# Moving the series of the dt tables from VectorE to GpSimd in passes 2 to 4

## The chip, the cores and the metric

The kernel runs on the eight cores of one Trainium2 chip. Each core runs the same program on its own inputs. The metric is the device time in microseconds of the slowest core; lower is better. A core has TensorE (PE, matrix products), VectorE (DVE), ScalarE (ACT), GpSimd (POOL) and SyncE (SP, which here issues DMAs). Each engine works through its own instructions in program order and stops at a semaphore that has not yet reached the value it waits for.

## What is computed

One step of a hybrid encoder layer: a sliding-window attention branch and a state-space (SSD) branch, each gated, merged and projected. The change touches dt, the step sizes of the SSD branch.

```python
q, k, v, z_a, xbc, z_b, dt_raw, g_a, g_b = jnp.split(h @ w_in, split_points(SPLITS), axis=-1)
...
dt = jax.nn.softplus(dt_raw.astype(jnp.float32) + dt_bias.astype(jnp.float32)).reshape(bsz, T, N_GROUPS, HEADS_PER_GROUP)
a = -jnp.exp(a_log.astype(jnp.float32)).reshape(N_GROUPS, HEADS_PER_GROUP)
y, h_last = ssd_scan(xs, dt, a, bm, cm, h0)
```

Inside ssd_scan:

```python
acs = jnp.cumsum(dt * a, axis=2)
xdt = x * dt[..., None]
decay_end = jnp.exp(acs[:, :, -1:] - acs)
states = jnp.einsum('bcjgn,bcjghp->bcghpn', bm, xdt * decay_end[..., None])
```

There are 16 heads and 2048 prompt tokens; a core owns 256 of them and 8 sample tokens. The state that enters its own tokens is built from all earlier tokens.

## The kernel before

A core first does the attention of its own tokens. Then it goes through the earlier tokens in four **passes**, of 4, 3, 4 and 3 tiles of 128 tokens (pass 1 also carries the own tokens). In a pass it projects, tile by tile, the channels B (2 tiles), x (8) and in pass 1 C (2): this order is CONV_ORDER, numbered i = 0 to 41. Pass 2 starts at i = 12, pass 3 at 22, pass 4 at 32. For every tile TensorE projects (lines 1667 to 1669), ScalarE copies the result and starts the convolution (lines 838, 852), VectorE does its three other taps (line 1337), ScalarE applies silu, TensorE transposes (1843), VectorE weighs x with the dt table (1351), TensorE adds to the state (1856) and VectorE accumulates it. Weights are split into a high part (ScalarE, line 741) and a low part w_lo (VectorE, line 1164) three tiles ahead. After the passes come the SSD of the own tokens beside the gates, then the output projections.

The **dt tables** of a pass are columns of one tensor, 16 a tile: 48 columns in passes 2 and 4, 64 in pass 3. For pass p they run like this. TensorE projects dt and turns it to token rows (turn_dt). VectorE adds the bias (dt_bias, line 1274), ScalarE makes exp(-|z|) (dt_exps, lines 894 and 895). VectorE then forms softplus with a series (dt_tables): e = exp(-|z|) divided by e + 2, u = e squared, a polynomial in u by Horner's rule, dt = max(z, 0) + 2 e w, a mask, and e = -dt * a. Stage 0 of it stands at i = 12, 22 and 32, behind that tile's taps, stage 1 one tile later. The last operation (line 1303) raises the semaphore dt_scaled. Two tiles after stage 0, TensorE's cumulate (lines 1820 and 1821) waits for dt_scaled and makes the sums; VectorE's dt_decays (from line 1313) waits for these. Operations that follow one another on one engine's data are chained with a semaphore of the engine (own).

In passes 2 and 3 TensorE goes straight from cumulate to the **mean** of the first block of the next pass's x (line 1696). It is a product with ones of what GpSimd's spread_pass (line 652; in pass 4's case after a memset) wrote to column_sums, and waits for spread_ready.

GpSimd has little to do in the passes: tails in pass 1, the row statistics (row_roots, lines 643 to 647), spread_pass(3) and spread_pass(4) at the head of passes 2 and 3, the DMA issues of the x blocks of passes 3 and 4 (line 588) and of the SSD rows (line 597). Where each of these stands is written out in its loop over CONV_ORDER.

Of the kernel before, what the change touches and what calls it, by code (L numbers as in the profile page):

```python
# [19 lines left out]
ALU = mybir.AluOpType  # L20
# [4 lines left out]
P = 128  # L25
# [6 lines left out]
NH = 16  # L32
# [47 lines left out]
C_MASK = C_PICK + MINE  # L80
# [150 lines left out]
def build_program():  # L231
# [84 lines left out]
    def words(at, *shape, rows=P, of=shared):  # L316
        n = int(np.prod(shape))
        v = of[0:rows, at:at + n]
        if len(shape) == 1:
# [88 lines left out]
             "rel_made rel_copied dve_chain act_chain pool_chain "  # L408
             "scored biased maxed exped normalised turned turn_copied weighed at_copied "
             "conv_copied tails_kept tap_ready taps_done conv_ready b_turned b_kept x_turned x_weighed "  # L410
             "states_made states_added w_dt_hi w_dt_ready dt_copied dt_turned dt_biased dt_exped dt_chain dt_scaled acs_made acs_kept "
             "decay_sums decays_ready acs_turned zb_ready acs_rows_kept "
             "s_x_turned s_xdt s_xde s_gb s_gb_masked s_b_kept s_rows s_picked s_mine s_segs s_mixed s_mix_ready s_into "
             "s_inter s_intra s_y1 s_y2 s_y s_states s_decayed s_state "
# [80 lines left out]
    with es, nc.Block() as block:  # L495
# [71 lines left out]
        def _(pool):  # L567
# [87 lines left out]
            def spread_pass(p):  # L655
# [7 lines left out]
                    last = spread_root(LEAD + m * P, ident, TILE_OF[p] + m)  # L663
                last.then_inc(S["spread_ready"], 1)

            pool.memset(fill, 0.0).then_inc(S["fill_ready"], 1)
            pool.wait_ge(S["squared"], 2)
            load_small()
# [6 lines left out]
            for t in CONV_ORDER:  # L675
                if t in TAILED:
                    keep_tails(t)
                if t[2] == 1:
                    load_row(PASS_STEP[t] + 1)
                    if PASS_STEP[t] == ROW_GROUPS[0]:  # L680
                        row_roots(0, ROW_GROUPS[0])
                        spread_pass(2)
                    if t == ("C", 1, 1):
                        row_roots(*ROW_GROUPS)
                if 1 < t[2] < PASSES and PASS_STEP[t] == 0:
                    spread_pass(t[2] + 1)
                if t[0] == "x" and t[1] == KT - 1 and t[2] <= PASSES - 2:
                    load_next_h(t[2])
                if t == ("x", KT - 1, PASSES - 1):
                    load_ssd_rows()  # L690
# [459 lines left out]
        def _(dve):  # L1150
            chain = [0]

            def own(ins):

                chain[0] += 1
                ins.then_inc(S["dve_chain"], 1)
                dve.wait_ge(S["dve_chain"], chain[0])
# [120 lines left out]
            def dt_tables(p, stage):  # L1278
# [4 lines left out]
                if stage == 0:  # L1283
                    dve.wait_ge(S["dt_exped"], p)
                    own(dve.tensor_scalar(u, e, 2.0, None, ALU.add))
                    own(dve.reciprocal(u, u))
                    own(dve.tensor_tensor(e, e, u, ALU.mult))
                    own(dve.tensor_tensor(u, e, e, ALU.mult))
                    own(dve.tensor_scalar(w, u, 1.0 / 15, None, ALU.mult))
# [277 lines left out]
            for i, t in enumerate(CONV_ORDER):  # L1567
# [6 lines left out]
                if i in DT_FROM:  # L1574
                    dt_bias(DT_FROM[i])
                for stage in range(2):
                    if i - stage in DT_TABLES:
                        dt_tables(DT_TABLES[i - stage], stage)
                if i in DT_SUMS:
                    dt_decays(DT_SUMS[i])  # L1580
# [581 lines left out]
```

## Time and profile before

| | us |
|---|---|
| runs, median (lowest to highest) | 666.76 (666.34 to 670.88) |
| profiled execution, its time | 668.2 |
| its span on the slowest core (core 3) | 666.3 |
| spans of the other cores | 659.3 to 665.3 |

| engine, core 3 | busy, share of the span |
|---|---|
| PE | 610.4, 92% |
| DVE | 441.1, 66% |
| ACT | 355.0, 53% |
| POOL | 74.2, 11% |

The profile is of one execution. A row of a timeline gives the start, the duration, the engine, the line, the operation with its output and inputs, its shape, how many like it were merged into the row, and in brackets how long the engine stood idle before it and what released it. A row of merged operations lasts from the first one's start to the last one's end. All times below are microseconds from the start of the span on core 3.

### The profile page before, as it was taken

Reading aid. Unit: us, or ns where it says so; the run is one execution under the profiler, and the core shown is the slowest. Engines: PE = TensorE matmul, PEld = TensorE weight load, DVE = VectorE, ACT = ScalarE, POOL = GpSimd, SP = SyncE. Lnnn points to the kernel's source line nnn. Section 1 sums busy time; section 2 is a strip of 40 time slices with the busy share of each in tenths; the row PEclk is TensorE's granted clock in tenths of the full one; section 3 lists DMA queues with packets and bytes.
Section 4 is the critical chain, followed back from the end, with each engine's and each line's share of the span. In section 5 each row is a group of like instructions: output and inputs, shape, how many; then the busy total and the mean of one; then the engine's idle time right before and its main releaser. Section 6 shows DMA issues by size and latency. Waiting matters only on the chain.

```text
span 666.3 us, 13144 instructions; the slowest of 8 cores (659.3 to 666.3 us)
## 1 busy us (share of the span) xinstructions
PE 610.4 (92%) x4508; PEld 584.5 (88%) x4508; DVE 441.1 (66%) x777; ACT 355.0 (53%) x643; POOL 74.2 (11%) x115
## 2 busy tenths in 40 slices
PE   6898988499999998879799999999997989999898
PEld 4797987489999998879699999899996979998897
DVE  2969889502655467568938795776789682657654
ACT  3558757622765465458435753584484433265432
POOL 0130024210103012400020002000011210100000
PEclk9999999789999999989999999999998987899989
DMA  7643673121433236223252322933342422348653
GB/s 212 195 133 126 187 209 98 32 64 32 128 96 119 78 96 200 85 74 106 74 151 74 87 73 75 229 113 94 106 150 63 135 90 93 108 148 244 202 159 127
DMA packets 30944, 81.07 MB, mean 122 GB/s; under 512 B 3232, under 2 KB 13344, under 8 KB 30880
## 3 DMA queue, kind: packets, MB, share of 16 engines
q1 hardware_dynamic: 27248, 67.60, 33.5%
q0 software_dynamic: 3632, 12.64, 7.3%
q8 instruction: 37, 0.61, 0.4%
q14 instruction: 27, 0.22, 0.1%
HBM read 77.23 MB, written 2.73 MB: 120 GB/s over the span
## 4 chain that ended last, share of the span: by engine, by line
PE 61%; DVE 15%; ACT 8%; issue 8%; DMA 6%; DVEq 1%; POOL 0%; ACTq 0%; SPq 0%; POOLq 0%
PE banks L1667 16%; PE banks L1668 15%; PE banks L1669 15%; DMA w_lo_f<-w_tiles 5%; DVE w_lo L1164 3%; DVE shared L1337 3%; PE banks L1856 2%; DVE hp_f L1201 2%; PE banks L1843 2%; ACT w_hi L741 2%; PE banks L1799 1%; DMA ho_hi_f<-x_t 1%; PE banks L1800 1%; ACT shared L803 1%; ACT shared L852 1%
## 5 line engine op out<-in xcount | busy, mean ns | idle before, releaser
L1667 PE MATMUL banks<-hp,w_hi 128*128 128x258 f32 (+2 forms) x544 | 166.9, 307 | 2.8 <-DVE w_lo L1164 2.8
L1337 DVE SCALAR_TENSOR_TENSOR shared<-shared,params_sb 128x385 f32<-128x385 f32 (+3 forms) x126 | 96.0, 762 | 106.6 <-POOL shared L575 59.5
L1668 PE MATMUL banks<-hp,w_hi 128*128 128x258 f32 (+2 forms) x544 | 163.5, 300 | 0.0
L1669 PE MATMUL banks<-hp,w_lo 128*128 128x258 f32 (+2 forms) x544 | 163.5, 300 | 0.0
L741 ACT ACTIVATE w_hi<-w_lo_f 128x1024 fp32r<-128x1024 f32 x110 | 115.5, 1051 | 89.6 <-DMA w_lo_f<-w_tiles 85.7
L1164 DVE TENSOR_TENSOR w_lo<-w_lo_f,w_hi 128x1024 fp32r<-128x1024 f32 x103 | 126.4, 1228 | 51.0 <-ACT w_hi L741 49.9
L1667 PE MATMUL banks<-ho_hi,w_hi 128*128 128x264 f32 (+3 forms) x432 | 133.1, 308 | 1.9 <-DVE shared L1233 1.0
L1668 PE MATMUL banks<-ho_lo,w_hi 128*128 128x264 f32 (+3 forms) x432 | 128.3, 297 | 0.0
L1669 PE MATMUL banks<-ho_hi,w_lo 128*128 128x264 f32 (+3 forms) x432 | 128.0, 296 | 0.0
L1667 PEld LDWEIGHTS banks<-hp,w_hi 128*128 128x128 f32 x544 | 103.3, 190 | 3.5 <-issue 3.2
L1668 PEld LDWEIGHTS banks<-hp,w_hi 128*128 128x128 f32 x544 | 103.2, 190 | 0.1
L1669 PEld LDWEIGHTS banks<-hp,w_lo 128*128 128x128 f32 x544 | 102.9, 189 | 0.0
L1667 PEld LDWEIGHTS banks<-ho_hi,w_hi 128*128 128x128 f32 x432 | 83.8, 194 | 5.7 <-issue 5.2
L1668 PEld LDWEIGHTS banks<-ho_lo,w_hi 128*128 128x128 f32 x432 | 83.7, 194 | 0.8 <-issue 0.5
L1669 PEld LDWEIGHTS banks<-ho_hi,w_lo 128*128 128x128 f32 x432 | 83.3, 193 | 0.0
L838 ACT ACTIVATE shared<-banks 128x258 f32<-128x258 f32 (+3 forms) x72 | 30.1, 420 | 76.3 <-PE banks L1669 76.3
L1667 PE MATMUL banks<-at_hi,w_hi 128*128 128x264 f32 x128 | 40.4, 316 | 1.1 <-DVE at_lo L1384 0.6
L1668 PE MATMUL banks<-at_lo,w_hi 128*128 128x264 f32 x128 | 39.3, 307 | 0.0
L1669 PE MATMUL banks<-at_hi,w_lo 128*128 128x264 f32 x128 | 39.3, 307 | 0.0
L852 ACT ACTIVATE shared<-shared,params_sb 128x385 f32<-128x385 f32 (+3 forms) x42 | 34.6, 823 | 8.4 <-ACT shared L838 7.2
L864 ACT ACTIVATE shared<-shared 128x512 f32<-128x512 f32 (+1 forms) x40 | 22.9, 571 | 18.1 <-DVE shared L1337 17.9
L1856 PE MATMUL banks<-shared 128*128 128x128 f32 x224 | 30.7, 277 | 0.0
(245 smaller groups left out, 901.6 us busy)
## 6 DMA issues: line engine op xcount, KB each, us to landing
w_lo_f<-w_tiles SPq DMA_DIRECT2D x110, 512.0 KB, 3.9
row_tile<-x_rows POOLq DMA_DIRECT2D x10, 512.0 KB, 3.8
hp_f<-x_t SPq DMA_DIRECT2D x2, 1032.0 KB, 14.0
hp_f<-x_t POOLq DMA_DIRECT2D x2, 1032.0 KB, 11.9
hp_f<-acs_dram POOLq DMA_DIRECT2D x2, 1024.0 KB, 13.5
hp_f<-x_t SPq DMA_DIRECT2D x2, 776.0 KB, 9.2
hp_f<-x_t POOLq DMA_DIRECT2D x2, 776.0 KB, 9.6
shared<-x_t SPq DMA_DIRECT2D x1, 1056.0 KB, 11.1
```

The costliest lines, as they stand in the source:

```text
L741: act.activation(w_hi[:, i % SLOTS, :, :], w_raw[:, i % SLOTS, :, :], ACT.Copy).then_inc(S["w_hi_ready"], 1)
L838: act.activation(pre[:, slot, at:at + n], bank_of(s)[:, 0:n], ACT.Copy).then_inc(S["act_emptied"], 1)
L852: act.activation(acc[:, i % 3, H0:at], pre[:, slot, H0:at], ACT.Identity, bias=conv_wb[:, c, TAPS:TAPS + 1], scale=conv_wb[:, c, H0:TAPS]) ...
L864: last = act.activation(acc[:, i % 3, LEAD:PASS_COLS[p]], acc[:, i % 3, LEAD:PASS_COLS[p]], ACT.Silu)
L1164: dve.tensor_tensor(w_lo[:, i % SLOTS, :, :], w_raw[:, i % SLOTS, :, :], w_hi[:, i % SLOTS, :, :].bitcast(FP32), ALU.subtract).then_inc(S[ ...
L1201: last = dve.scalar_tensor_tensor(h[:, k, :], x[:, k, :], params[:, A_NORM + k:A_NORM + k + 1], mean_place(b)[1], ALU.mult, ALU.mult)
L1337: ins = dve.scalar_tensor_tensor(acc[:, i % 3, H0:n], pre[:, slot, j:n - H0 + j], conv_wb[:, c, j:j + 1], acc[:, i % 3, H0:n], ALU.mult, A ...
L1667: pe.matmul(out, w_hi[:, w, k, :], hi[:, k, :], start=k == 0, stop=False)
L1668: pe.matmul(out, w_hi[:, w, k, :], lo[:, k, :], start=False, stop=False)
L1669: mm = pe.matmul(out, w_lo[:, w, k, :], hi[:, k, :], start=False, stop=k == KT - 1)
L1843: mm = pe.transpose(banks[:, 3, m * P:(m + 1) * P], acc[:, slot, LEAD + m * P:LEAD + (m + 1) * P], ident)
L1856: mm = pe.matmul(banks[:, 5 + i % 2, 0:P], b_tok[:, p % 2, m, g * P:(g + 1) * P], xw[:, i % 2, m, :], start=m == 0, stop=m == PASS_TILES[p ...
```

## The change

For passes 2 to 4 VectorE keeps four operations of the series (e + 2, its reciprocal, e divided by it, and the clipping of z, which moves forward) and then raises a new semaphore, dt_begun. GpSimd waits for it, does the rest and raises dt_scaled. GpSimd's chain has 20 operations where VectorE had 12, since each Horner step becomes a product and an addition, and other fused operations are split too. Stage 1 falls away on VectorE in these passes. Pass 1 stays as it was.

```diff
+            def dt_tables(p):
+
+                m = PASS_TABLES[p]
+                n = m.stop - m.start
+                z, e, u, w = (tables[:, i, m, :] for i in range(4))
+                pool.wait_ge(S["dt_begun"], p - 1)
+                own(pool.tensor_tensor(u, e, e, ALU.mult))
+                own(pool.tensor_scalar(w, u, 1.0 / 15, 1.0 / 13, ALU.mult, ALU.add))
+                for k in (11, 9, 7, 5, 3, 1):
+                    own(pool.tensor_tensor(w, w, u, ALU.mult))
+                    own(pool.tensor_scalar(w, w, 1.0 / k, None, ALU.add))
+                own(pool.tensor_tensor(e, w, e, ALU.mult))
+                own(pool.tensor_scalar(e, e, 2.0, None, ALU.mult))
+                own(pool.tensor_tensor(z, e, z, ALU.add))
+                own(pool.tensor_tensor(z, z, consts[:, C_MASK + m.start:C_MASK + m.stop].unsqueeze(2)
+                                       .to_broadcast([P, n, NH]), ALU.mult))
+                own(pool.tensor_tensor(e, z, a_exp[:, :].unsqueeze(1).to_broadcast([P, n, NH]), ALU.mult))
+                pool.tensor_scalar(e, e, -1.0, None, ALU.mult).then_inc(S["dt_scaled"], 1)
+
...
+                if CONV_AT[t] in DT_TABLES and DT_TABLES[CONV_AT[t]] > 1:
+                    dt_tables(DT_TABLES[CONV_AT[t]])
                 if 1 < t[2] < PASSES and PASS_STEP[t] == 0:
                     spread_pass(t[2] + 1)
...
                     own(dve.reciprocal(u, u))
+                    if p > 1:
+                        own(dve.tensor_tensor(e, e, u, ALU.mult))
+                        dve.tensor_scalar(z, z, 0.0, None, ALU.max).then_inc(S["dt_begun"], 1)
+                        return
                     own(dve.tensor_tensor(e, e, u, ALU.mult))
...
-                    if i - stage in DT_TABLES:
+                    if i - stage in DT_TABLES and (stage == 0 or DT_TABLES[i - 1] == 1):
                         dt_tables(DT_TABLES[i - stage], stage)
```

GpSimd at the head of pass 2, before: from the last row statistic to the spread for pass 3 and the loads for pass 4 (row_stats are the statistics, column_sums is what the spread writes, hp_f holds x).

```order
L647 TENSOR_SCALAR row_stats<-row_stats 128x6 [waits pool_own]
L652 TENSOR_SCALAR column_sums<-consts_sb,row_stats 128x4 [waits pool_own,mean_made]
L652 TENSOR_SCALAR column_sums<-consts_sb,row_stats 128x128 x4
L588 DMA hp_f<-x_t 128x8x194 [waits proj_done]
L588 DMA hp_f<-x_t 128x8x194
```

The same place in the change, with the first three and the last three of the twenty new operations on the tables.

```order
L647 TENSOR_SCALAR row_stats<-row_stats 128x6 [waits pool_own]
L672 TENSOR_TENSOR tables<-tables 128x48 [waits pool_own,dt_begun]
L673 TENSOR_SCALAR tables<-tables 128x48 [waits pool_own]
L675 TENSOR_TENSOR tables<-tables 128x48 [waits pool_own]
...
L680 TENSOR_TENSOR tables<-tables,consts_sb 128x48 [waits pool_own]
L682 TENSOR_TENSOR tables<-tables,a_exp 128x48 [waits pool_own]
L683 TENSOR_SCALAR tables<-tables 128x48 [waits pool_own]
L652 TENSOR_SCALAR column_sums<-consts_sb,row_stats 128x4 [waits mean_made]
L652 TENSOR_SCALAR column_sums<-consts_sb,row_stats 128x128 x4
```

The spread for the next pass now stands behind the chain, and the chain behind VectorE's signal.

VectorE in pass 2, before: from the series' first operation to the second set of taps after it (shared holds the convolution, w_lo the low part of a weight tile).

```order
L1285 TENSOR_SCALAR tables<-tables 128x48 [waits dt_exped]
L1286 RECIPROCAL tables<-tables 128x48 [waits dve_chain]
L1287 TENSOR_TENSOR tables<-tables 128x48 [waits dve_chain]
L1288 TENSOR_TENSOR tables<-tables 128x48 [waits dve_chain]
...
L1164 TENSOR_TENSOR w_lo<-w_lo_f,w_hi 128x1024 [waits w_hi_ready]
L1337 SCALAR_TENSOR_TENSOR shared<-shared,params_sb 128x385 [waits tap_ready]
L1337 SCALAR_TENSOR_TENSOR shared<-shared,params_sb 128x385 [waits dve_chain] x2
L1294 SCALAR_TENSOR_TENSOR tables<-tables 128x48
...
L1303 SCALAR_TENSOR_TENSOR tables<-tables,a_exp 128x48 [waits dve_chain]
L1164 TENSOR_TENSOR w_lo<-w_lo_f,w_hi 128x1024 [waits w_hi_ready]
L1337 SCALAR_TENSOR_TENSOR shared<-shared,params_sb 128x385 [waits tap_ready]
```

The same place in the change, on to the first operation that waits for TensorE's sums.

```order
L1306 TENSOR_SCALAR tables<-tables 128x48 [waits dt_exped]
L1307 RECIPROCAL tables<-tables 128x48 [waits dve_chain]
L1309 TENSOR_TENSOR tables<-tables 128x48 [waits dve_chain]
L1310 TENSOR_SCALAR tables<-tables 128x48 [waits dve_chain]
L1387 COPY state<-banks 128x128 [waits states_made]
L1185 TENSOR_TENSOR w_lo<-w_lo_f,w_hi 128x1024 [waits w_hi_ready]
L1362 SCALAR_TENSOR_TENSOR shared<-shared,params_sb 128x385 [waits tap_ready]
L1362 SCALAR_TENSOR_TENSOR shared<-shared,params_sb 128x385 [waits dve_chain] x2
L1185 TENSOR_TENSOR w_lo<-w_lo_f,w_hi 128x1024 [waits w_hi_ready]
L1362 SCALAR_TENSOR_TENSOR shared<-shared,params_sb 128x385 [waits tap_ready]
L1362 SCALAR_TENSOR_TENSOR shared<-shared,params_sb 128x385 [waits dve_chain] x2
L1338 COPY tables<-banks 128x48 [waits acs_made]
```

The w_lo subtraction and the taps close up, and line 1338, the reading of the sums, follows directly. TensorE's order is the same before and after. In pass 2 it reads:

```order
L1843 MATMUL banks<-consts_sb,shared 128x128 [waits conv_ready,x_weighed]
L1843 MATMUL banks<-consts_sb,shared 128x128 x2
L1820 MATMUL banks<-tables,consts_sb 128x48 [waits dt_scaled]
L1821 MATMUL banks<-tables,consts_sb 128x48
L1696 MATMUL banks<-column_sums,consts_sb 128x258 [waits spread_ready,rstd_made,acs_rows_kept]
L1667 MATMUL banks<-hp,w_hi 128x388 [waits w_lo_dve,act_emptied]
```

Nothing moved here, but dt_scaled and spread_ready, for which lines 1820 and 1696 wait, now both come from the end of GpSimd's queue.

## Rows read from the trace of the kernel before

**Rows 1.** Busy time by stage, core 3: stretch, length; PE, PEld, DVE, ACT, POOL; clock, DMA.
```profile
262.00:338.00 76.00, 63.87 (x383) 60.04 (x383) 55.23 (x104) 39.03 (x61) 7.97 (x16) 0.98 0.30 93
338.00:411.00 73.00, 73.00 (x604) 71.72 (x603) 53.89 (x101) 41.06 (x64) 3.84 (x6) 1.00 0.33 95
411.00:480.00 69.00, 66.04 (x437) 64.57 (x436) 49.38 (x97) 40.23 (x59) 4.04 (x4) 1.00 0.51 137
```
**Rows 2.** TensorE's waits, whole span: waiting line, releaser; us in total, times, longest.
```profile
PE banks L1820 <- DVE tables L1303: 5.0, 2, 4.2
```
**Rows 3.** Timeline of TensorE at the table and the mean, passes 2, 3, 4.
```profile
290.74 0.39 PE L1820 MATMUL banks<-tables,consts_sb 128*128 128x48 f32 x2 [4.17 <-DVE tables L1303]
...
291.33 0.77 PE L1696 MATMUL banks<-column_sums,consts_sb 128*128 128x258 f32 x1
...
361.02 0.33 PE L1820 MATMUL banks<-tables,consts_sb 128*128 128x64 f32 x2
...
361.41 0.38 PE L1696 MATMUL banks<-column_sums,consts_sb 128*128 128x194 f32 x1
...
432.05 0.39 PE L1820 MATMUL banks<-tables,consts_sb 128*128 128x48 f32 x2 [0.83 <-DVE tables L1303]
```
**Rows 4.** Timeline of VectorE, pass 2, around the series.
```profile
282.58 0.21 DVE L1287 TENSOR_TENSOR tables<-tables 128x48 f32<-128x48 f32 x1
...
284.73 1.22 DVE L1164 TENSOR_TENSOR w_lo<-w_lo_f,w_hi 128x1024 fp32r<-128x1024 f32 x1
285.87 2.07 DVE L1337 SCALAR_TENSOR_TENSOR shared<-shared,params_sb 128x385 f32<-128x385 f32 x3
...
290.38 0.21 DVE L1303 SCALAR_TENSOR_TENSOR tables<-tables,a_exp 128x48 f32<-128x48 f32 x1
...
299.31 2.07 DVE L1337 SCALAR_TENSOR_TENSOR shared<-shared,params_sb 128x385 f32<-128x385 f32 x3 [2.29 <-ACT shared L852]
```
**Rows 5.** Timeline of VectorE, passes 3 and 4.
```profile
351.95 0.23 DVE L1287 TENSOR_TENSOR tables<-tables 128x64 f32<-128x64 f32 x1
...
355.32 2.48 DVE L1337 SCALAR_TENSOR_TENSOR shared<-shared,params_sb 128x513 f32<-128x513 f32 x3
...
423.30 0.21 DVE L1287 TENSOR_TENSOR tables<-tables 128x48 f32<-128x48 f32 x1
```
**Rows 6.** Timeline of GpSimd, end of pass 1.
```profile
208.18 1.64 POOL L652 TENSOR_SCALAR column_sums<-consts_sb,row_stats 128x4 f32<-128x4 f32 x4 [0.24 <-POOL row_stats L647]
...
266.68 1.68 POOL L573 COPY tails<-shared 128x3 f32<-128x3 f32 x1 [3.98 <-ACT shared L852]
...
270.62 0.20 POOL L645 TENSOR_TENSOR row_stats<-row_stats 128x6 f32<-128x6 f32 x1
270.96 0.20 POOL L646 TENSOR_TENSOR row_stats<-row_stats 128x6 f32<-128x6 f32 x1
271.32 1.26 POOL L647 TENSOR_SCALAR row_stats<-row_stats 128x6 f32<-128x6 f32 x1 [0.16 <-POOL row_stats L646]
272.81 2.06 POOL L652 TENSOR_SCALAR column_sums<-consts_sb,row_stats 128x4 f32<-128x4 f32 x5 [0.24 <-POOL row_stats L647]
```
**Rows 7.** Timeline of VectorE beside two of these.
```profile
266.54 1.76 DVE L1210 TENSOR_TENSOR hp<-hp_f,hp 128x1552 fp32r<-128x1552 f32 x1
...
271.31 1.21 DVE L1164 TENSOR_TENSOR w_lo<-w_lo_f,w_hi 128x1024 fp32r<-128x1024 f32 x1
```
**Rows 8.** Busy time by stage, core 3, around two long waits of TensorE.
```profile
126.60:133.20 6.60, 0.01 (x1) 0.04 (x1) 4.42 (x6) 2.24 (x2) 2.36 (x1) 0.80 0.18 70
133.20:137.40 4.20, 4.20 (x20) 4.20 (x21) 1.30 (x2) 1.02 (x1) 0.00 (x0) 0.50 0.00 0
...
290.70:294.40 3.70, 3.67 (x13) 3.51 (x14) 3.27 (x7) 0.94 (x3) 0.00 (x0) 0.54 0.00 0
```
**Rows 9.** TensorE's waits from 300 to 332: us in total, times, longest.
```profile
PE banks L1843 <- DVE shared L1351: 3.1, 3, 1.4
PE banks L1799 <- DVE hp L1210: 2.5, 1, 2.5
```

More of the change, by code:

```diff
@@ L410, in build_program @@
              "conv_copied tails_kept tap_ready taps_done conv_ready b_turned b_kept x_turned x_weighed "
-             "states_made states_added w_dt_hi w_dt_ready dt_copied dt_turned dt_biased dt_exped dt_chain dt_scaled acs_made acs_kept "
+             "states_made states_added w_dt_hi w_dt_ready dt_copied dt_turned dt_biased dt_exped dt_begun dt_chain dt_scaled acs_made acs_kept "
              "decay_sums decays_ready acs_turned zb_ready acs_rows_kept "
```

## The prediction, made before the changed kernel ran

> **What bounds the kernel now.** I read the busy times by stage first. In passes 2 to 4 TensorE is busy for 63.87 of 76.00 us, 73.00 of 73.00 and 66.04 of 69.00, VectorE for 72 to 74% of them, GpSimd for 4 to 8 us [rows 1]. So whatever makes TensorE wait in these passes lengthens them, and VectorE's share alone says little. Next the waits: TensorE waits for the dt tables (line 1820, released by line 1303, the last operation of the series) for 5.0 us in two places, 4.2 of them in one [rows 2]. The third view is TensorE's timeline at that place. In pass 2 it stands idle for 4.17 us and gets the table at 290.74; in pass 3 the table is there when TensorE comes (361.02, no idle time in the row); in pass 4 it waits 0.83 us, to 432.05 [rows 3]. So the series is already the last thing TensorE waits for in two of three passes, and has nearly no slack in the third. What replaces it must be compared with these three moments. Behind the table stands a second moment: the mean of the next pass's first block (line 1696), at 291.33 and 361.41 [rows 3], which needs what GpSimd's spread_pass writes.
>
> **What goes away on VectorE.** Twelve operations a pass. In pass 2 that is nearly all that stood between 283.1 and the w_lo subtraction at 284.73, and the stretch behind the taps of 285.87, up to the end of line 1303 at 290.59 [rows 4]. VectorE's next operations come up to 2.7 us sooner, but this earns nothing: TensorE is behind the table, not behind VectorE's later work, and VectorE's next taps but one, at 299.31, wait 2.29 us for ScalarE, which waits for TensorE [rows 4]. I count the relief at 0.
>
> **When the new chain can start.** VectorE signals after e\*u and the clipping of z. In pass 2 e\*u (line 1287) starts at 282.58 and takes 0.21; a step of 0.1 between chained operations (three taps of 0.62 make 2.07) and 0.2 for the clipping give 283.1. A signal between engines takes 0.15 (line 1303 ends at 290.59, TensorE starts at 290.74) [rows 3, 4]. GpSimd starts at 283.25. By the same steps it starts at 352.65 in pass 3 (351.95 + 0.23 + 0.3 + 0.15) and at 423.95 in pass 4 [rows 5].
>
> **How long it takes undisturbed.** The chain has 20 operations of 48 columns (64 in pass 3), each waiting for the one before. No GpSimd operation of this size is in the trace. On 6 columns one takes 0.20, and starts follow each other after 0.34 to 0.36, so 0.15 is the step between [rows 6]. Four operations of line 652 take 1.64 and five take 2.06, so one of 128 columns takes 0.42 [rows 6]. Between the two lie 0.28 for 48 columns and 0.30 for 64. The chain is then 20 x 0.43 - 0.15 = 8.45 us, and 20 x 0.45 - 0.15 = 8.85 in pass 3. Bounds: 0.20 each (6.85 us) and 0.42 each (11.25 us). I take the interpolation.
>
> The Trainium skill (GPSIMD Engine Reference, section "Performance versus the Vector engine") gives a two-input add of 2048 columns as 4497 ns against VectorE's 2293. Were that ratio of 1.96 to hold at 48 columns, each operation would be an estimated 0.41 us, the chain 11.05, and the sum below would end near 695. The rows here price small operations nearer 0.28, and I go by them.
>
> **What it loses to VectorE.** A three-column copy took 1.68 us where six-column operations take 0.20: it began at 266.68 inside a VectorE operation that ran from 266.54 to 268.30, and ended 0.06 after it. A six-column operation took 1.26 beside one that ran from 271.31 to 272.52, and ended 0.06 after that [rows 6, 7]. Both VectorE operations read two tensors in SBUF, as the taps and the w_lo subtraction do. So an operation of the chain that comes up while one of these runs waits for its end. Between 283.25 and the end of the chain VectorE has two w_lo subtractions (1.2 each, at 284.73 and behind line 1303 before) and two sets of three taps (0.62 each, 0.76 in pass 3) to do; then it stops itself, since its next operation reads the sums that TensorE makes from the table [rows 4, 5]. Each of these eight holds the chain up for its length less about 0.3, since the step of 0.15 and the start of the waiting operation run meanwhile: 2 x 0.9 + 6 x 0.32 = 3.8 us, in pass 3 2 x 0.9 + 6 x 0.46 = 4.6. Bounds: nothing (the VectorE operations always fall between), and the full lengths, 6.1 and 7.0. I take the middle way, as the two blocked rows show waits for the whole rest of the VectorE operation.
>
> The Trainium skill (SBUF — State Buffer, section "Who interferes with whom") says the same as a rule: a VectorE instruction with two SBUF inputs contends with a GpSimd instruction that reads SBUF, and whichever starts later is held. The two blocked rows agree. It speaks against this change: with it the sum is the one below, without it that of the first rival.
>
> **The sum.** Pass 2: 283.25 + 8.45 + 3.8 = 295.5, TensorE has the table at 295.65 instead of 290.74. Then spread_pass for pass 3, which stood done at 274.87 [rows 6], is queued on GpSimd behind the chain: 0.24 + 2.06 [rows 6], so 297.8, and line 1696 starts at 297.95 instead of 291.33: 6.6 us lost. Its cover until now was that GpSimd did it 16 us ahead. Pass 3: 352.65 + 8.85 + 4.6 = 366.1; the spread for pass 4 is a memset and three operations, 0.24 + 0.1 + 3 x 0.42 = 1.6, so 367.85 instead of 361.41: 6.4 lost. Pass 4: 423.95 + 12.25 + 0.15 = 436.35 instead of 432.05: 4.3 lost; no spread follows. Together 17.3. No DMA issue stands between: the loads of the next x blocks and of the SSD rows are queued ahead of the chain of their pass.
>
> TensorE's clock adds to it. After the 4.17 us stall of pass 2 the granted clock was 0.54 for 3.70 us, near the 1.2 GHz level, and after a stall of 6.60 us it was 0.50 for 4.20 [rows 8]: 1.7 and 2.1 us of work lost. Pass 2 pays this already; passes 3 and 4, with stalls of 6.4 and 5.1 us where there was none or 0.83, pay it anew: 2 x 1.9 = 3.8. The bounds are 0 and 2 x 2.1.
>
> 17.3 + 3.8 = 21.1 on the profiled execution's own 668.2 us, so 689.3. The median of the runs is 666.76, 1.4 lower; so I forecast 687.9, rounded to **688 us**.
>
> **The rivals.** (1) *The chain runs unhindered*, the case on the other side. If the two engines hardly meet, 12.2 us fall away, 5.1 remain, and no new stall is long enough to speak of: 671.9, within 1%. It decides where the waits for VectorE stay under 1.6 us over three passes, half a microsecond in each. For it: VectorE's chained operations leave gaps of 0.1. Against: both rows of [rows 6, 7]; and one w_lo alone costs 0.9. Chance 0.10. (2) *The loss is caught up.* Between 300 and 332 TensorE waits 5.6 us for VectorE [rows 9]; if VectorE, with less to do, were ahead by then, pass 2 would lose 1.0 instead of 6.6, and the end would be 682. Against: VectorE in that stretch starts from taps that wait for TensorE's own product (299.31) [rows 4]. Chance 0.08. (3) *The operations are dearer*: 0.42 each, the 128-column price, adds 20 x 0.14 (0.12 in pass 3), together 8.0: 696; the full lengths of the VectorE operations add 7: 695. Chance 0.11. (4) *The chain is hidden*, and the two old waits of 5.0 us vanish: 661.8 at best. That needs 20 operations in about 5 us, 0.25 a start, where the shortest seen follow after 0.34. Chance 0.02.
>
> **How the numbers follow.** The forecast has 0.69. The range takes in rivals 2 and 3 and, at the low end, 2 together with no loss of clock (678), at the high end a little over rival 3: 678 to 697. About 1% (6.7 us) is what a measurement of this kernel can tell from no change. Rival 1 and half of rival 4 are within it: 0.11. Half of rival 4 is faster: 0.01. The rest is slower: 0.88.
>
> **What would show it.** TensorE's row at the table should show idle times near 9, 5 and 5 us in passes 2, 3 and 4 (now 4.17, none, 0.83), and its row at the mean a further 1.5 to 2 for the spread in passes 2 and 3. GpSimd's 20 operations should span 12 to 13.5 us, those beside w_lo over 1 us each and those free of VectorE about 0.28. Granted clock near 0.5 should stand behind the stalls of passes 3 and 4. The forecast is wrong if operations beside VectorE's taps take no longer than free ones, if a free one is far from 0.28, or if the stretch from 300 to 332 is shorter by what was lost before it.

## The result, and the profile after

The changed kernel takes 690.04 us (median of 4 runs, 687.63 to 691.81) where the kernel before, run beside it, takes 668.63: a ratio of 1.0308, 95% interval 1.0255 to 1.036. That is slower by 21.4 us. The forecast was 688, range 678 to 697, with slower as the likeliest sign. In some executions the cores of one die, once of both, show a lower granted clock than the others do; the two experiments below that were run a second time are therefore compared by the mean span of the other die's four cores, and the one execution with both dies lower is left out. The profiled execution took 688.78 us; its slowest core is core 1, and all rows of the changed kernel below are of that core. Its lines are shifted: the series on GpSimd is lines 672 to 683, the cumulate is line 1845, the mean 1721, the taps 1362, the w_lo subtraction 1185.

The page's busy times, and its chain of work that ended last:

```profile
PE 616.2 (90%) x4508; PEld 590.1 (86%) x4508; DVE 435.0 (63%) x741; ACT 355.0 (52%) x643; POOL 102.0 (15%) x175
...
PE 57%; DVE 15%; issue 9%; ACT 8%; DMA 6%; POOL 5%; DVEq 0%; ACTq 0%; POOLq 0%; SPq 0%
```

VectorE does 6 us less and GpSimd 28 us more, and GpSimd stands with 5% in the chain that sets the end. Busy time by stage, cut at the same matmuls as in [rows 1] (columns as there):

```profile
262.70:345.60 82.90, 64.34 (x383) 60.49 (x383) 53.15 (x92) 39.01 (x61) 17.45 (x36) 0.94 0.26 85
345.60:427.55 81.95, 76.25 (x604) 74.65 (x603) 51.52 (x89) 40.92 (x64) 13.94 (x26) 0.96 0.28 85
427.55:503.85 76.30, 68.65 (x437) 67.44 (x436) 47.32 (x85) 40.32 (x59) 13.58 (x24) 0.96 0.43 124
```

The three passes were 76.00, 73.00 and 69.00 us long [rows 1] and are now 82.90, 81.95 and 76.30: 23.15 us more, on one core against another. TensorE's busy time in them rises from 202.91 to 209.24 us for the same matmuls, 6.3 us, because the clock column reads 0.94 to 0.96 where it read 0.98 to 1.00; the other 16.8 us are idle time. Matched matmul by matmul on every core, the end of pass 4 comes 21.6 us later against the start of pass 2 (mean of eight cores, 19.7 to 23.1). That is the whole loss: before pass 2 and behind pass 4 the cores differ by -8.1 to 4.1 us, with means of -0.6 and -1.5, so these traces show no cost of the change there.

TensorE's timeline at the table and the mean in the three passes:

```profile
296.51 0.63 PE L1845 MATMUL banks<-tables,consts_sb 128*128 128x48 f32 x2 [9.23 <-POOL tables L683]
...
298.76 1.20 PE L1721 MATMUL banks<-column_sums,consts_sb 128*128 128x258 f32 x2 [1.20 <-POOL column_sums L652]
...
374.06 0.66 PE L1845 MATMUL banks<-tables,consts_sb 128*128 128x64 f32 x2 [5.24 <-POOL tables L683]
...
375.61 0.98 PE L1721 MATMUL banks<-column_sums,consts_sb 128*128 128x194 f32 x2 [0.46 <-POOL column_sums L652]
...
453.08 0.63 PE L1845 MATMUL banks<-tables,consts_sb 128*128 128x48 f32 x2 [5.88 <-POOL tables L683]
```

Against [rows 3] the wait for the table grows from 4.17 to 9.23, from nothing to 5.24 and from 0.83 to 5.88 us, and its releaser is now GpSimd's last operation. The mean, which never waited before, waits 1.20 and 0.46 for the spread. The sum of the added idle time is 17.0 us.

GpSimd's timeline in pass 2, where the twenty operations run:

```profile
283.95 1.32 POOL L672 TENSOR_TENSOR tables<-tables 128x48 f32<-128x48 f32 x1 [10.67 <-DVE tables L1310]
285.43 0.24 POOL L673 TENSOR_SCALAR tables<-tables 128x48 f32<-128x48 f32 x1 [0.16 <-POOL tables L672]
285.81 0.28 POOL L675 TENSOR_TENSOR tables<-tables 128x48 f32<-128x48 f32 x1
...
287.39 0.61 POOL L676 TENSOR_SCALAR tables<-tables 128x48 f32<-128x48 f32 x1 [0.16 <-POOL tables L675]
288.15 0.53 POOL L675 TENSOR_TENSOR tables<-tables 128x48 f32<-128x48 f32 x1
288.84 1.11 POOL L676 TENSOR_SCALAR tables<-tables 128x48 f32<-128x48 f32 x1 [0.16 <-POOL tables L675]
290.10 0.28 POOL L675 TENSOR_TENSOR tables<-tables 128x48 f32<-128x48 f32 x1
...
293.34 0.33 POOL L676 TENSOR_SCALAR tables<-tables 128x48 f32<-128x48 f32 x1 [0.16 <-POOL tables L675]
...
296.03 0.33 POOL L683 TENSOR_SCALAR tables<-tables 128x48 f32<-128x48 f32 x1 [0.16 <-POOL tables L682]
296.34 2.06 POOL L652 TENSOR_SCALAR column_sums<-consts_sb,row_stats 128x4 f32<-128x4 f32 x5
```

And VectorE's in the same stretch:

```profile
283.93 1.22 DVE L1185 TENSOR_TENSOR w_lo<-w_lo_f,w_hi 128x1024 fp32r<-128x1024 f32 x1
...
286.47 2.07 DVE L1362 SCALAR_TENSOR_TENSOR shared<-shared,params_sb 128x385 f32<-128x385 f32 x3 [1.33 <-ACT shared L873]
288.46 1.31 DVE L1185 TENSOR_TENSOR w_lo<-w_lo_f,w_hi 128x1024 fp32r<-128x1024 f32 x1
290.50 2.07 DVE L1362 SCALAR_TENSOR_TENSOR shared<-shared,params_sb 128x385 f32<-128x385 f32 x3 [0.73 <-ACT shared L873]
```

Read the two side by side. GpSimd's operation of 283.95 comes up 0.02 behind a w_lo subtraction that ends at 285.15, and ends at 285.27. The same operation from 290.10, with VectorE between two pieces of work, takes 0.28. The one of 288.84 stands beside the second subtraction (to 289.77) and ends at 289.95; those of 287.39 and 288.15 stand beside taps. Eight of the twenty operations are held up in each pass. The chain spans 12.41 us here (283.95 to 296.36), 13.64 in pass 3 and 12.43 in pass 4.

The granted clock behind the three stalls (columns as in [rows 1]; the first stretch begins 4.4 us ahead of the end of its stall):

```profile
292.10:302.30 10.20, 4.60 (x14) 4.31 (x15) 3.14 (x10) 0.52 (x1) 5.05 (x14) 0.50 0.00 1
373.90:380.70 6.80, 6.18 (x27) 6.05 (x28) 3.11 (x11) 0.00 (x0) 1.35 (x5) 0.51 0.01 2
452.40:459.20 6.80, 6.12 (x20) 6.15 (x21) 2.87 (x10) 0.00 (x0) 0.38 (x2) 0.51 0.00 0
```

It is at the 1.2 GHz level for 10.2, 6.8 and 6.8 us. Before, it read 0.54 over the 3.70 us behind the stall of pass 2 [rows 8], and 1.00 over all of passes 3 and 4 [rows 1]. On five of its eight cores the kernel before had a second such stretch near 330 us, 3.4 us long (6.8 on one), at the end of the wait of 2.5 us [rows 9]; in this execution of the changed kernel no core has it.

### The profile page after: what moved, and what is told of

Read it like the earlier page. It is cut to its first block, busy times and chain, and to the rows that moved or that the text cites. A ratio compares the mean times of both kernels' runs of the same rounds, so it can differ in the third digit from the quotient of the medians.

```text
span 687.1 us, 13192 instructions; the slowest of 8 cores (677.6 to 687.1 us)
## 1 busy us (share of the span) xinstructions
PE 616.2 (90%) x4508; PEld 590.1 (86%) x4508; DVE 435.0 (63%) x741; ACT 355.0 (52%) x643; POOL 102.0 (15%) x175
## 4 chain that ended last, share of the span: by engine, by line
PE 57%; DVE 15%; issue 9%; ACT 8%; DMA 6%; POOL 5%; DVEq 0%; ACTq 0%; POOLq 0%; SPq 0%
PE banks L1692 15%; PE banks L1693 14%; PE banks L1694 14%; DMA w_lo_f<-w_tiles 5%; DVE w_lo L1185 3%; DVE shared L1362 2%; PE banks L1881 2%; POOL tables L676 2%; ACT w_hi L762 2%; DVE hp_f L1222 2%; PE banks L1868 1%; PE banks L1824 1%; PE banks L1825 1%; DMA ho_hi_f<-x_t 1%; POOL tables L675 1%
## 5 line engine op out<-in xcount | busy, mean ns | idle before, releaser
L1692 PE MATMUL banks<-hp,w_hi 128*128 128x258 f32 (+2 forms) x544 | 169.2, 311 | 1.9 <-DVE w_lo L1185 1.9
L1693 PE MATMUL banks<-hp,w_hi 128*128 128x258 f32 (+2 forms) x544 | 165.3, 304 | 0.0
L1694 PE MATMUL banks<-hp,w_lo 128*128 128x258 f32 (+2 forms) x544 | 165.2, 304 | 0.0
L1692 PEld LDWEIGHTS banks<-hp,w_hi 128*128 128x128 f32 x544 | 105.1, 193 | 2.6 <-issue 2.2
L1693 PEld LDWEIGHTS banks<-hp,w_hi 128*128 128x128 f32 x544 | 104.9, 193 | 0.1
L1694 PEld LDWEIGHTS banks<-hp,w_lo 128*128 128x128 f32 x544 | 104.6, 192 | 0.0
L1692 PE MATMUL banks<-at_hi,w_hi 128*128 128x264 f32 x128 | 38.8, 303 | 0.8 <-DVE shared L1527 0.5
L1693 PE MATMUL banks<-at_lo,w_hi 128*128 128x264 f32 x128 | 37.7, 295 | 0.0
L1694 PE MATMUL banks<-at_hi,w_lo 128*128 128x264 f32 x128 | 37.7, 294 | 0.0
```

The source lines that it names most:

```text
L1692: pe.matmul(out, w_hi[:, w, k, :], hi[:, k, :], start=k == 0, stop=False)
L1693: pe.matmul(out, w_hi[:, w, k, :], lo[:, k, :], start=False, stop=False)
L1694: mm = pe.matmul(out, w_lo[:, w, k, :], hi[:, k, :], start=False, stop=k == KT - 1)
```

## The experiments

Ratios are to the kernel before on the same chip, whose median was 668.2 us beside three of them (the spread ahead, the matmuls without a reader, the two halves together) and 674.4 beside the other four. A difference in us is such a ratio on 668 us.

### One SBUF input on VectorE beside the chain

```diff
+                    if i in [AT[CONV_ORDER[n]] + AHEAD for n in (12, 13, 22, 23, 32, 33)]:
+                        with nc.allow_low_precision(reason="one element"):
+                            dve.tensor_reduce(w_lo[:, i % SLOTS, :, :], w_raw[:, i % SLOTS, :, :].unsqueeze(3), AX.X,
+                                              ALU.add).then_inc(S["w_lo_dve"], 1)
...
+                    if i in (13, 14, 23, 24, 33, 34):
+                        ins = dve.tensor_reduce(acc[:, i % 3, H0:n], pre[:, slot, j:n - H0 + j].unsqueeze(2), AX.X, ALU.add)
```

> The changed kernel in which the VectorE operations that run beside GpSimd's chain in passes 2 to 4 read one tensor in SBUF instead of two: the w_lo subtractions and the tap operations at six blocks become a tensor_reduce over an axis of length one. This leaves out part of the convolution and of the low part of the weights at these blocks. Theory (an operation of GpSimd that comes up while VectorE reads two tensors in SBUF waits for its end): the operations of over 1 us and those of 0.46 to 0.87 go, each takes its free duration (two tensors 0.28, one tensor and a number 0.33, pass 3 0.32 and 0.37), the chain spans 11 x 0.28 + 8 x 0.33 + 0.24 + 19 x 0.15 = 8.8 us instead of 12.4, in pass 3 9.6 instead of 13.6; 3.6 + 4.0 + 3.6 = 11.2 us go from the stalls, and stretches of half clock behind the shorter stalls of passes 3 and 4 may go too (up to 5 us more): 673 to 679 us. Rival 1 (GpSimd's operations are slow by themselves, or any VectorE work beside them holds them, whatever it reads): the chain stays at 12.4 and 13.6 us and the time near 690. Rival 2 (the blocked time is caught up behind the stalls anyway): the chain gets shorter, the time stays within 2 us of 690.

Measured: ratio 1.0113 (1.0087 to 1.014). GpSimd's two commonest operations in passes 2 and 4, grouped by line and form (busy us, mean ns; then the idle time before them), in the changed kernel:

```profile
L676 POOL TENSOR_SCALAR tables<-tables 128x48 f32<-128x48 f32 x12 | 7.4, 616 | 1.9 <-POOL tables L675 1.9
L675 POOL TENSOR_TENSOR tables<-tables 128x48 f32<-128x48 f32 x12 | 4.9, 412 | 1.8
```

and with one input on VectorE:

```profile
L676 POOL TENSOR_SCALAR tables<-tables 128x48 f32<-128x48 f32 x12 | 4.0, 333 | 1.9 <-POOL tables L675 1.9
...
L675 POOL TENSOR_TENSOR tables<-tables 128x48 f32<-128x48 f32 x12 | 3.4, 286 | 1.8
```

TensorE's waits for the table in that version:

```profile
294.83 0.64 PE L1853 MATMUL banks<-tables,consts_sb 128*128 128x48 f32 x2 [5.75 <-POOL tables L683]
...
370.57 0.41 PE L1853 MATMUL banks<-tables,consts_sb 128*128 128x64 f32 x2 [1.24 <-POOL tables L683]
...
443.75 0.39 PE L1853 MATMUL banks<-tables,consts_sb 128*128 128x48 f32 x2 [2.37 <-POOL tables L683]
```

VectorE still works beside the chain (a w_lo takes 1.21 as before, a tap 0.55 instead of 0.62), and not one operation of the chain is held: 333 and 286 ns instead of 616 and 412. The chain spans 8.93, 9.64 and 8.92 us, the stalls are shorter by 3.48, 4.00 and 3.51, together 11.0. The ratio falls by 0.0195, 13 us give or take 4, the 11.0 and some clock (the changed kernel itself was not measured beside this version).

The kind of VectorE's operation changed here too, not only its inputs. The trace of the changed kernel tells the two apart. In pass 4 VectorE multiplies two tensors of which one, banks, lies in PSUM, where TensorE writes; the first row is VectorE's, the second GpSimd's:

```profile
444.24 0.68 DVE L1376 TENSOR_TENSOR shared<-banks,tables 128x512 f32<-128x512 f32 x1
...
444.63 0.33 POOL L676 TENSOR_SCALAR tables<-tables 128x48 f32<-128x48 f32 x1 [0.16 <-POOL tables L675]
```

GpSimd's operation comes up inside VectorE's, takes the 0.33 us of a free one, and does so on all eight cores. So it is VectorE's second SBUF input that holds GpSimd up, not that VectorE runs, and not GpSimd's own pace; both rivals fall. The Trainium skill (SBUF — State Buffer, section "Who interferes with whom") has it that a VectorE instruction with at most one SBUF input, outside its two-port modes, does not contend with GpSimd, and that the tensor reduction never does; this run agrees, with 333 and 286 ns.

### The eight more operations by themselves

The series stays on VectorE, but split as GpSimd has it (first half; the second likewise):

```diff
+                    if p > 1:
+                        own(dve.tensor_scalar(w, u, 1.0 / 15, 1.0 / 13, ALU.mult, ALU.add))
+                        for k in (11, 9):
+                            own(dve.tensor_tensor(w, w, u, ALU.mult))
+                            own(dve.tensor_scalar(w, w, 1.0 / k, None, ALU.add))
+                        own(dve.tensor_tensor(w, w, u, ALU.mult))
+                        return
```

> The kernel before, the series left on VectorE, but in passes 2 to 4 written in the operations that the change has to use on GpSimd: multiplication and addition as operations of their own, eight more operations a pass (two in the first half, six in the second). It tells the price of splitting from the price of the other engine. Theory: an operation with its step takes 0.31 us on VectorE, so the table comes 8 x 0.31 = 2.5 us later in each pass; TensorE waits at the table for 6.7 us in pass 2, about 2.5 in pass 3 less what slack there is, 3.3 in pass 4: together 6 to 7.5 us, with 0 to 5 us for the clock behind the new stalls: 674 to 680 us where before is 668. The rest of the change's 21.4 us is then the engine's. Rival (the table of passes 3 and 4 has slack that the trace does not show, and the wait of pass 2 is covered by the wall at the mean): under 3 us slower, 671 or less, and nearly all of the loss is GpSimd's.

Measured: ratio 1.0076 (1.0048 to 1.0105), 5.1 us. TensorE at the table:

```profile
292.32 0.63 PE L1841 MATMUL banks<-tables,consts_sb 128*128 128x48 f32 x2 [6.17 <-DVE tables L1312]
...
368.22 0.41 PE L1841 MATMUL banks<-tables,consts_sb 128*128 128x64 f32 x2 [2.00 <-DVE tables L1312]
...
442.81 0.39 PE L1841 MATMUL banks<-tables,consts_sb 128*128 128x48 f32 x2 [2.59 <-DVE tables L1312]
```

The waits grow by 2.00, 2.00 and 1.76 us, 5.8 together, about three quarters of what eight operations of 0.31 would make three times. So about a quarter of the 21.4 us is the price of writing the series without fused operations, measured on VectorE. The theory's mechanism holds, its size was a little high (674 to 680 us expected, 673 measured on 668). Without the contention the change cost 7.6 us (ratio 1.0113), so some 2.5 us are left beyond the splitting, a difference of two measurements each good to about 2. The traces don't put them at the table: TensorE waits there 5.75, 1.24 and 2.37 us for GpSimd's free chain, no longer than the 6.17, 2.00 and 2.59 for VectorE's split one. In the traced executions passes 2 to 4 are even shorter with GpSimd's free chain, 7.3 us over the kernel before against 8.7 (means of eight cores). What GpSimd's version has and this one lacks is the wait for the spread at the mean, 1.19 and 0.92 us; whether that is the 2.5 was not tried. So a cost of GpSimd's own pace is not shown.

### The change in pass 4 alone

```diff
-                if CONV_AT[t] in DT_TABLES and DT_TABLES[CONV_AT[t]] > 1:
+                if CONV_AT[t] in DT_TABLES and DT_TABLES[CONV_AT[t]] == PASSES:
...
-                    if p > 1:
+                    if p == PASSES:
```

> The change made in pass 4 alone: GpSimd has the series of that pass, VectorE keeps those of passes 1 to 3. Theory (each pass pays for itself: what its stall grows by, and the clock behind it): the stall at the table of pass 4 grows from 0.83 to some 5.9 us and half clock for 3.4 to 6.8 us stands behind it, 1.7 to 3.4 us of work, so the kernel is 5.05 + 2.5 = 7.5 us slower than the kernel before, 675 to 676 us where that is 668. Rival 1 (most of the loss hangs on pass 2, with the spread queued behind its chain and the mean behind that): under 3 us slower, 671 or less. Rival 2 (a third of the whole loss of 21.4 is not the pass's own; the loss of one pass makes the next one's worse): well apart from 7.5 in either direction.

Measured: ratio 1.0126 (1.0101 to 1.0151), 8.5 us. TensorE's row in pass 4:

```profile
443.01 0.63 PE L1845 MATMUL banks<-tables,consts_sb 128*128 128x48 f32 x2 [6.20 <-POOL tables L683]
```

One pass costs a good third of the whole, with a wait of 6.20 us; pass 2 keeps its 4.2. Matched matmul by matmul, pass 4 is 7.3 us longer than before (mean of eight cores), as in the changed kernel. So pass 4 pays for itself, and both rivals fall; passes 2 and 3 were not tried alone.

### The spread ahead of the chain

```diff
+                if 1 < t[2] < PASSES and PASS_STEP[t] == 0:
+                    spread_pass(t[2] + 1)
                 if CONV_AT[t] in DT_TABLES and DT_TABLES[CONV_AT[t]] > 1:
                     dt_tables(DT_TABLES[CONV_AT[t]])
-                if 1 < t[2] < PASSES and PASS_STEP[t] == 0:
-                    spread_pass(t[2] + 1)
```

> The changed kernel with one piece of GpSimd's order undone: spread_pass for the next pass is issued ahead of the twenty operations of the dt tables instead of behind them. If the spread in the queue behind the chain costs time of its own, as the prediction's sum has it, TensorE's idle time in front of the mean of the next pass (1.20 us in pass 2 and 0.46 us in pass 3 of the changed kernel) goes, and so do some 1.7 us of the whole: near 688.4 us, a ratio to the kernel before of 1.028 instead of 1.031. The chain itself starts when it did, because GpSimd is idle for over 10 us before it. The rival, that the wait for the dt table alone sets the loss and the mean is late whatever the spread does (the idle time moves to another place behind it), gives 690 us as now.

Measured: ratio 1.0355 (1.0289 to 1.0422), an interval that holds the rival's 1.031 and just misses the theory's 1.028; the changed kernel's own ratio is no sharper (1.0255 to 1.036). TensorE's timeline in pass 2:

```profile
298.39 0.63 PE L1845 MATMUL banks<-tables,consts_sb 128*128 128x48 f32 x2 [9.24 <-POOL tables L683]
...
299.25 1.19 PE L1721 MATMUL banks<-column_sums,consts_sb 128*128 128x258 f32 x2
```

The mean no longer waits, in pass 3 neither. Yet the end of pass 4 comes only 0.7 us sooner than in the changed kernel (mean of eight cores, from 3.8 sooner to 0.7 later): on six of eight cores a stretch at half clock, 3.4 to 6.8 us long, stands behind the wait of 2.5 us near 333, where the changed kernel had none. So it was run again beside the changed kernel.

> The spread ahead of GpSimd's chain, once more, beside the changed kernel on the same chip and with more runs. The first look showed TensorE's idle time ahead of the mean (1.20 and 0.46 us) gone, but on some cores a stretch of half clock of 3.4 to 6.8 us behind the 2.5 us wait near 333 us, which the changed kernel had on fewer. Theory (the spread behind the chain costs its own 1.7 us, and what the clock does near 333 us is a matter of chance, equal in both): 1.7 us less than the changed kernel, 0.0025 of the time. Rival (the shorter stall in pass 2 is followed by more half clock later, so that the gain is given back): 0 to 0.7 us less, or none.

The mean span of the undisturbed die's four cores is 665.3 us before, 685.8 changed, 684.5 with the spread ahead, standard errors 0.5 to 0.9. The 1.3 ± 1.2 us between the last two decide nothing. The changed kernel showed the half clock near 333 there too, on all four of these cores. What the spread's place is worth stays open between nothing and about 3 us.

### Matmuls without a reader in the stalls

```diff
+                for _ in range({1: 0, 2: 38, 3: 22, 4: 24}[p]):
+                    pe.matmul(banks[:, 7, 3 * P:4 * P], ident, ident, start=True, stop=True)
                 pe.wait_ge(S["dt_scaled"], p)
```

> The changed kernel with extra matmuls on TensorE, 38, 22 and 24 of 128 x 128 in passes 2, 3 and 4, in front of its wait for the dt table, whose product nobody reads. They fill most of the idle time (9.2, 5.2 and 5.9 us in the changed kernel) and add nothing if they end before the table comes. Theory (the fall of the clock behind the stalls is a loss of its own on top of the idle time): the stretches of half clock behind the three stalls (10.2, 6.8 and 6.8 us in the changed kernel) go or get much shorter, some 3.4 us of work come back at each that goes, and the time is 680 to 685 us. Rival (the clock behind the stalls costs nothing, since the work there waits for other engines anyway, or the clock falls all the same): 690 us, or more where the extra matmuls end after the table comes.

Measured: ratio 1.028 (1.021 to 1.0349), near 687 us, which holds part of the theory's range and the rival's 690. TensorE's timeline, on core 1 in pass 2 and on core 3 in passes 3 and 4:

```profile
284.99 8.65 PE L1845 MATMUL banks<-consts_sb 128*128 128x128 f32 x76
294.00 0.39 PE L1847 MATMUL banks<-tables,consts_sb 128*128 128x48 f32 x2 [0.35 <-POOL tables L683]
...
371.44 0.41 PE L1847 MATMUL banks<-tables,consts_sb 128*128 128x64 f32 x2 [0.33 <-POOL tables L683]
...
448.16 0.39 PE L1847 MATMUL banks<-tables,consts_sb 128*128 128x48 f32 x2 [0.56 <-POOL tables L683]
```

And its clock behind the stalls of passes 3 and 4, on core 0 (columns as in [rows 1]):

```profile
370.00:378.00 8.00, 6.75 (x57) 6.48 (x57) 3.95 (x14) 0.69 (x2) 4.39 (x11) 1.00 0.12 45
452.00:460.00 8.00, 8.00 (x49) 7.97 (x48) 4.39 (x12) 3.92 (x6) 0.00 (x0) 1.00 0.22 68
```

Against the start of its pass the table comes when it did, and the clock stays at 1.00 behind both stalls on all eight cores, where it was 0.51. The end of pass 4 comes 4.7 us sooner (mean of eight cores, 2.4 to 5.8); in pass 2, where a wait of 1.64 us for the spread is left, nearly nothing is won. Once more, beside the changed kernel:

> The matmuls without a reader ahead of the wait for the table, once more, beside the changed kernel on the same chip and with more runs. In the first look the half clock behind the stalls of passes 3 and 4 was gone and that of pass 2 down from 10.2 to 3.4 us, and TensorE came 4.7 us sooner to the end of pass 4, a mean over eight cores. Theory (the clock is a loss of its own beside the idle time): 4 to 5 us less than the changed kernel, a ratio to the kernel before lower by 0.006 to 0.0075. Rival (the extra work brings a lower clock elsewhere, in the stages behind, and gives it back): within 1 us of the changed kernel.

By the undisturbed die 681.5 us against 685.8, 4.3 ± 1.3 less, as the 4.7 of the traces. The clock is a loss of its own, of 4 to 5 us by both figures (2 to 7 is what this run alone allows); that rival falls.

### What else stood behind the table

The first attempt at something better than both: the series stays on VectorE, its two halves together, without the taps and the w_lo subtraction between.

```diff
                 for stage in range(2):
-                    if i - stage in DT_TABLES:
-                        dt_tables(DT_TABLES[i - stage], stage)
+                    late = stage if i < PASS_TILES[1] else 0
+                    if i - late in DT_TABLES:
+                        dt_tables(DT_TABLES[i - late], stage)
```

> The kernel before (series on VectorE) with both halves of the dt tables of passes 2 to 4 issued at once, at the block where the first half stands, instead of one block apart with a set of taps and a w_lo subtraction between. If TensorE's wait for the table is what lengthens pass 2 and what follows VectorE's taps has slack, the table of pass 2 comes some 3.5 us sooner, the wait of 4.2 us in pass 2 shrinks to under 1 us and its half clock of 3.4 us behind it goes, the 0.8 us of pass 4 go too: 662 to 664 us against 668 before. The rival: the taps and w_lo that now come later by the second half (ten operations of about 0.33 us) make TensorE wait there instead: 668 us or a little over.

Measured: ratio 1.0008 (0.9975 to 1.0042). TensorE, then VectorE, in pass 2:

```profile
288.76 0.39 PE L1821 MATMUL banks<-tables,consts_sb 128*128 128x48 f32 x2 [0.78 <-DVE tables L1303]
...
298.29 0.67 PE L1697 MATMUL banks<-column_sums,consts_sb 128*128 128x258 f32 x2 [2.51 <-DVE tables L1322]
```

```profile
291.85 1.22 DVE L1164 TENSOR_TENSOR w_lo<-w_lo_f,w_hi 128x1024 fp32r<-128x1024 f32 x1
293.90 2.07 DVE L1337 SCALAR_TENSOR_TENSOR shared<-shared,params_sb 128x385 f32<-128x385 f32 x3 [0.83 <-ACT shared L852]
...
297.94 0.21 DVE L1322 TENSOR_TENSOR tables<-tables,later 128x48 f32<-128x48 f32 x1
```

The wait of 4.2 us is down to 0.78, and most of the 3.4 us is given back at once: the mean of the second block waits 2.51 us for sums (line 1322) that VectorE makes behind a set of taps, and half clock for 3.4 us follows; at 310 TensorE is 0.9 us ahead of the kernel before on this core. That is neither theory as written, though nearer to the rival. The turn of a block now also waits 0.66 us in pass 3, where nothing waited, and 2.34 in pass 4, where it was 0.33 and the table took another 0.83. So the next version keeps the two halves together in pass 2 only and lets the sums go ahead of those taps:

```diff
+                    at = i - (stage if DT_TABLES.get(i - 1) != 2 and DT_TABLES.get(i) != 2 else 0)
+                    if at in DT_TABLES:
+                        dt_tables(DT_TABLES[at], stage)
...
+                if DT_SUMS.get(i + 1) == 2:
+                    dt_decays(2)
```

> The kernel before (series on VectorE, fused operations) with VectorE's order changed in pass 2 alone: both halves of the dt tables stand together at the block of the first half, and the copies and sums behind the cumulate (dt_decays), which the mean of the next pass's second block waits for, stand one set of taps sooner. With both halves together in all three passes, the stall of 4.2 us at the table fell to 0.8 us, but 2.5 us turned up ahead of the mean, whose sums came no sooner because VectorE had a set of taps to do first that waited for ScalarE. Theory (that second wall is VectorE's order alone): neither stall is left in pass 2, the sums end some 2.7 us sooner, the half clock of 3.4 us behind goes too: 4 to 5 us faster than before, 663 to 664 us where before is 668. Rival 1 (the taps, now later by the 2.3 us of the sums, make TensorE wait ahead of the next turn of a block): 667 to 668 us, with an idle time at the turn of that block. Rival 2 (a third wall stands close behind, in the loads or in ScalarE's work for the same blocks): 666 us.

Measured: ratio 0.9971 (0.995 to 0.9993), 2 us faster. TensorE, then ScalarE, in pass 2:

```profile
289.59 0.39 PE L1823 MATMUL banks<-tables,consts_sb 128*128 128x48 f32 x2 [0.78 <-DVE tables L1303]
...
309.32 0.87 PE L1846 MATMUL banks<-consts_sb,shared 128*128 128x128 f32 x3 [3.11 <-DVE shared L1351]
```

```profile
301.31 1.28 ACT L902 ACT_TABLE_LOAD   x1
...
303.42 1.28 ACT L864 ACT_TABLE_LOAD   x1
```

The wait at the mean is gone and that at the table down to 0.78. TensorE is 3.5 us ahead at 300 (5 on two cores), then 3.11 us go at the turn of a block that cost 1.26 before, with half clock behind them. The theory's 4 to 5 us are missed; the place is the first rival's, the time the second's. That its input is late because ScalarE changes its function table twice just before (2.6 us) is read from the order of the rows and was not tried. It is the one version that is faster than the kernel before, by 0.3%.

## Why the prediction was right, and where it was off

**The direction and the sum.** 21.1 us were predicted; the two profiled executions differ by 20.6 and the medians by 21.4. The 688 stood on a median of 666.76 from three runs; with a fourth it is 668.63, on which the same sum gives 689.7. The wait for the table, the contention with VectorE and the clock are each shown by a run of their own; what the spread ahead of the mean is worth is not. The total is closer than its stages: passes 2, 3 and 4 lose 5.4, 8.9 and 7.3 us (means of eight cores), where the sum with its clock has 6.6, 8.3 and 6.2. That these errors cancel is luck.

**The chain.** Predicted 12.25, 13.45, 12.25; measured 12.41, 13.64, 12.43. This is closer than its two parts. The undisturbed chain was put at 8.45 and 8.85 us and is 8.93 and 9.64 with the contention taken away: the step that missed is "0.28 for 48 columns and 0.30 for 64" as one price for all twenty. An operation of two tensors does take 0.28 (0.32 in pass 3), but one of a tensor and a number takes 0.33 (0.37), and there are eight of those. The waits for VectorE were put at 3.8, 4.6, 3.8 (the first sum comes to 3.7) and are 3.48, 4.00, 3.51 (chain less free chain). One error covered the other.

The Trainium skill's ratio of 1.96 (GPSIMD Engine Reference, section "Performance versus the Vector engine"), weighed ahead of the run, does not carry over to this size: 0.28 against VectorE's 0.21 for the two-tensor operation is 1.3, and by the distance from start to start, 0.44 against 0.31, it is 1.4.

**The loss of each pass.** Pass 2, predicted 6.6: the table 5.06 later, the mean then 2.25 behind it instead of 0.59, together 6.7. At 328 it is 6.4 (mean of eight cores). Behind that, five cores win back 1.3 to 2.7 us, the five on which the kernel before has half clock near 330 and the changed kernel has not; this the prediction did not see. Whether the change takes that stretch away is open, since on the undisturbed die the changed kernel, run again, had it on every core. Pass 3, predicted 6.4: 5.24, and the mean 1.55 behind the table instead of 0.39, together 6.4. But only 1.20 and 0.46 us of that show as idle time at the mean, where "a further 1.5 to 2" was predicted, since the cumulate's matmuls between run at half clock and fill part of it; so some of the clock's loss was counted in both terms. Pass 4, predicted 4.3: the table comes 4.5 later against the start of the pass, while the wait grows by 5.05, because TensorE no longer waits 0.33 us for VectorE at a turn and comes to the table some 0.5 us sooner, only to wait there. The relief that the prediction counted "at 0" is real and lands in the stall, so it earns nothing.

**The clock.** "2 x 1.9 = 3.8" for passes 3 and 4 took over stretches of 3.70 and 4.20 us; behind the new stalls they are 6.8, and this term was too small. The matmuls without a reader gave back 2.3 us in pass 3 and 2.8 in pass 4, and 4.7 in all (means of eight cores). That pass 2 "pays this already" held, although the stretch there grew from about 3.7 to 10.2 us: TensorE was busy for only 4.60 of the 10.2, since the last 4.4 us of the stall itself (292.1 to 296.51) and the wait of 1.20 for the spread lie in it.

**The rivals.** The unhindered chain needed under 1.6 us of waits for VectorE over three passes; there were 11.0. VectorE's relief does not catch the loss up between 300 and 332: on core 1 the matmuls are 2.7 us later than before ahead of pass 2 and 9.6 at 300 and at 328; what comes back behind that is the clock's. The dearer operations were dearer only by 0.05 in eight of twenty (in pass 3 by 0.07, and by 0.02 in the eleven of two tensors). The hidden chain needed 5 us and takes 8.9 even when free.

## What to carry to other kernels

Before giving an idle engine a chain of small operations, ask what waits for its end, not how idle the engine is: the same series, with eight more operations and eight of its twenty held up by a neighbour that reads two tensors in SBUF, turned waits of 5 us into 20 us. Look then for the wait behind the one you remove: here, with the first wait down to 0.8 us, two more stood within 20 us of it, and 3.4 us of gain came out as nothing, then as 2. And count the clock behind each new stall apart from the stall itself; matmuls that nobody reads showed it to be a fifth of the loss.

## What was not expected of the hardware

On GpSimd an operation of one tensor and one number (0.33 us on 48 columns) takes longer than one of two tensors (0.28), and one with two numbers (line 673) less than either, 0.24. From the start of one to the start of the next, in the chain that nothing holds up, these three take 0.48, 0.44 and 0.38 us. A held operation of GpSimd ends 0.12 to 0.24 us behind the VectorE operation that held it, so about half of its free duration is still to come then. VectorE itself lost hardly anything: w_lo took 1.22 to 1.31 us, against 1.22 before.
